# Dense FFN gate and up in two products a step instead of three

**Profile.** How to read it: one execution, slowest core, us unless ns; L and a number is a source line. 1 busy time by engine, 2 the same in 40 slices (tenths; PEclk the granted TensorE clock), 3 DMA queues, 4 the chain that set the end, 5 groups by cost and what they waited for, 6 DMA issues and landing times.

```text
span 1576.5 us, 24077 instructions
## 1 busy us (share of the span) xinstructions
PE 1552.0 (98%) x9052; PEld 1357.9 (86%) x9052; DVE 1200.1 (76%) x1079; ACT 976.0 (62%) x972; POOL 82.5 (5%) x82
## 2 busy tenths in 40 slices
PE   7999999999999999999999999999999999999998
PEld 7999999899998999999788888888888888888886
DVE  5586675555445487675789998989989899898996
ACT  4563545544445564645577777777777777677774
POOL 3012100000000112100000000000000000000000
PEclk9999999999999999999999999999999999999999
DMA  7334553554554334555479998899989999899993
GB/s 273 134 117 172 191 189 145 178 189 185 186 187 160 108 134 160 187 189 213 160 270 373 365 358 340 343 371 357 365 328 349 375 358 367 327 349 373 348 374 128
DMA packets 57236, 404.98 MB, mean 257 GB/s; under 512 B 6848, under 2 KB 6976, under 8 KB 8656
## 3 DMA queue, kind: packets, MB, share of 16 engines
q1 hardware_dynamic: 56016, 399.77, 67.5%
q0 software_dynamic: 1152, 4.26, 0.9%
HBM read 402.96 MB, written 1.05 MB: 256 GB/s over the span
## 4 chain that ended last, share of the span: by engine, by line
PE 94%; DVE 3%; ACT 2%; issue 1%; DMA 0%; DVEq 0%; SPq 0%; POOL 0%; ACTq 0%
PE ps L1589 29%; PE ps L1591 28%; PE ps L1590 28%; PE ps L2143 1%; PE ps L1656 1%; PE ps L1860 1%; ACT whi L889 1%; DVE wlo L981 1%; PE ps L1776 0%; ACT whi L501 0%; DVE wlo L1490 0%; PE ps L1672 0%; DMA h<-x 0%; PE ps L1922 0%; PE ps L2104 0%
## 5 line engine op out<-in xcount | busy, mean ns | idle before, releaser
L1490 DVE TENSOR_TENSOR wlo<-raw_e,whi 128x2048 fp32r<-128x2048 f32 x261 | 597.6, 2292 | 73.3 <-ACT whi L889 65.6
L889 ACT ACTIVATE whi<-raw_e 128x2048 fp32r<-128x2048 f32 x261 | 499.3, 1914 | 56.2 <-PE ps L1591 43.4
L981 DVE TENSOR_TENSOR wlo<-raw,whi 128x2048 fp32r<-128x2048 f32 x113 | 266.7, 2364 | 134.8 <-ACT whi L501 134.5
L501 ACT ACTIVATE whi<-raw 128x2048 fp32r<-128x2048 f32 x113 | 216.3, 1915 | 103.8 <-PE ps L1591 103.0
L1589 PE MATMUL ps<-whi,xn_r 128*128 128x512 f32 x696 | 278.6, 400 | 0.6 <-issue 0.6
L1591 PE MATMUL ps<-wlo,xn_r 128*128 128x512 f32 x696 | 272.3, 391 | 0.0
L1590 PE MATMUL ps<-whi,o_both 128*128 128x512 f32 x696 | 271.3, 390 | 0.0
L1589 PE MATMUL ps<-u_hi,whi 128*128 128x256 f32 x912 | 260.4, 286 | 0.5 <-DVE wlo L981 0.5
L1590 PE MATMUL ps<-u_hi,wlo 128*128 128x256 f32 x912 | 258.0, 283 | 0.0
L1591 PE MATMUL ps<-u_lo,whi 128*128 128x256 f32 x912 | 257.9, 283 | 0.0
L1589 PEld LDWEIGHTS ps<-u_hi,whi 128*128 128x128 f32 x912 | 174.8, 192 | 5.9 <-issue 3.1
(11 more groups left out here) (334 smaller groups left out, 2022.9 us busy)
## 6 DMA issues: line engine op xcount, KB each, us to landing
raw_e<-units SPq DMA_DIRECT2D x264, 1024.0 KB, 4.9
raw<-units SPq DMA_DIRECT2D x115, 1024.0 KB, 4.9
xtok<-mem POOLq DMA_DIRECT2D x2, 1024.0 KB, 5.5
xc<-gain_rows POOLq DMA_DIRECT2D x4, 512.0 KB, 6.4
h<-x SPq DMA_DIRECT2D x2, 512.0 KB, 4.6
out<-xn SPq DMA_DIRECT2D x1, 512.0 KB, 2.7
out<-xn SPq DMA_DIRECT2D x2, 256.0 KB, 2.6
wdt<-w_dt SPq DMA_DIRECT2D x1, 64.0 KB, 5.1
```

What stands on the lines that cost most here:

```text
L501: act.activation(whi[:, u % HL, :], raw_at(u), ACT.Copy).then_inc(hi_made, 1)
L889: act.activation(whi[:, (MOE0 + j) % HL, :], raw_e[:, (RAW + j) % RAW_E, :], ACT.Copy).then_inc(hi_made, 1)
L981: dve.tensor_tensor(out=wlo[:, u % HL, :], in0=raw_at(u), in1=whi[:, u % HL, :].bitcast(F32), op=ALU.subtract).then_inc(lo_made, 1)
L1490: dve.tensor_tensor(out=wlo[:, (MOE0 + j) % HL, :], in0=raw_e[:, (RAW + j) % RAW_E, :], in1=whi[:, (MOE0 + j) % HL, :].bitcast(F32), op=AL ...
```

**Timings so far.**

| | before |
|---|---|
| median of 3 runs | 1577.47 us (1577.28, 1577.47, 8829.29) |
| profiled execution | 1578.19 us, span 1576.5 us |
| granted TensorE clock | 0.999 |
| busy: TensorE, VectorE, ScalarE | 1552.0, 1200.1, 976.0 us |
| chain that ended last | PE 94%, DVE 3%, ACT 2%, issue 1% |
| ScalarE split of a unit, mixing and dense FFN (L501) | 113 times, mean 1915 ns |
| VectorE split of a unit, mixing and dense FFN (L981) | 113 times, mean 2364 ns |

**Task.**

```python
D_MODEL = 1024; SEQ = 256; D_FF = 2816
def swiglu(u, w_gate, w_up, w_down):
    return (jax.nn.silu(u @ w_gate) * (u @ w_up)) @ w_down
...
u = rmsnorm(h, norm_ffn[i])
if i % 2 == 0:
    h = h + swiglu(u, ffn_w_gate[j], ffn_w_up[j], ffn_w_down[j])
```

**Modification.** The high and low tokens `u_hi` and `u_lo` become two halves of one buffer `u_both`. In gate and up of chunks 1 to 10, one product of `whi` with both halves (512 columns) writes a whole bank: `whi*u_hi` left, `whi*u_lo` right; `wlo*u_hi` is added to the left half (256 columns). Gate now has banks 2 and 3, up has 0 and 1, in each chunk. The two halves are added outside: ScalarE copies the right half to SBUF, VectorE adds the left half; ScalarE then takes silu of the gate in SBUF, and VectorE multiplies by the up. The turned activations of chunk 0 go to bank 1 instead of 0. All else is as before.

```diff
@@ -160,8 +160,8 @@
         whi = sb("whi", [P, HL, UNIT], F32R)
         wlo = sb("wlo", [P, HL, UNIT], F32R)
 
-        u_hi = sb("u_hi", [P, KD, S], F32R)
-        u_lo = sb("u_lo", [P, KD, S], F32R)
+        u_both = sb("u_both", [P, 2, KD, S], F32R)
+        u_hi, u_lo = u_both[:, 0], u_both[:, 1]
         m_hi = sb("m_hi", [P, KD, S], F32R)
         m_lo = sb("m_lo", [P, KD, S], F32R)
         o_hi = sb("o_hi", [P, 4, S], F32R)
@@ -296,6 +296,8 @@
             ("xs_ps", "xs_max", "xs_exp", "xs_p", "xp_turned", "xp_out", "xo_ps", "xo_hi", "xo_lo"))
         gu_ps, f_silu, f_act, f_hi, f_lo = (sem(n) for n in
             ("gu_ps", "f_silu", "f_act", "f_hi", "f_lo"))
+        gate_ps, f_gate_lo, f_gate, f_up_lo, f_up = (sem(n) for n in
+            ("gate_ps", "f_gate_lo", "f_gate", "f_up_lo", "f_up"))
         r_ps, r_mask, r_exp, r_rank, r_done, r_twice, ut_hi = (sem(n) for n in
             ("r_ps", "r_mask", "r_exp", "r_rank", "r_done", "r_twice", "ut_hi"))
         sel_made, selT_ps, selT_out, ue_ps, ue_hi_out, ue_lo_out = (sem(n) for n in
@@ -818,19 +820,41 @@
                         if t == 0:
                             feed(FFN0 + 3)
                     act.wait_ge(f_turn, 1)
-                    act.activation(hT_hi[:, 0, :, :], ps[:, 0, :].rearrange("p (f s) -> p f s", f=2),
+                    act.activation(hT_hi[:, 0, :, :], ps[:, 1, :].rearrange("p (f s) -> p f s", f=2),
                                    ACT.Copy).then_inc(f_hi, 2)
 
+                    def gate_low(c, f):
+
+                        if f == 0:
+                            act.wait_ge(gate_ps, c)
+                        else:
+                            act.wait_ge(unit_used, FFN0 + 3 * c)
+                        act.wait_ge(f_act, 2 * c - 1 + f)
+                        act.activation(sg[:, f, :], ps[:, 2 + f, S:2 * S], ACT.Copy).then_inc(f_gate_lo, 1)
+
+                    def up_low(c, f):
+
+                        if f == 0:
+                            act.wait_ge(gu_ps, c + 1)
+                        else:
+                            act.wait_ge(unit_used, FFN0 + 3 * c + 1)
+                        act.wait_ge(f_lo, 2 * c - 1 + f)
+                        act.activation(act_f[:, f, :], ps[:, f, S:2 * S], ACT.Copy).then_inc(f_up_lo, 1)
+
+                    def gate_silu(c, f):
+
+                        act.wait_ge(f_gate, 2 * c - 1 + f)
+                        act.activation(sg[:, f, :], sg[:, f, :], ACT.Silu).then_inc(f_silu, 1)
+
                     for c in range(1, CH):
-                        for f in range(2):
-                            n = 2 * c + f
-                            feed(FFN0 + up_unit(c) + 2)
-                            if f == 0:
-                                act.wait_ge(gu_ps, c + 1)
-                            else:
-                                act.wait_ge(unit_used, FFN0 + up_unit(c) + 1)
-                            act.wait_ge(f_act, n - 1)
-                            act.activation(sg[:, f, :], ps[:, n % 4, 0:S], ACT.Silu).then_inc(f_silu, 1)
+                        feed(FFN0 + 3 * c + 1)
+                        gate_low(c, 0)
+                        gate_low(c, 1)
+                        feed(FFN0 + 3 * c + 2)
+                        gate_silu(c, 0)
+                        up_low(c, 0)
+                        gate_silu(c, 1)
+                        up_low(c, 1)
                         if c >= 2:
                             act.wait_ge(unit_used, FFN0 + down_unit(c - 2) + 1)
                         for f in range(2):
@@ -1359,16 +1383,22 @@
                         if t == 0:
                             feed(FFN0 + 3)
                     dve.wait_ge(f_hi, 2)
-                    dve.tensor_tensor(out=hT_lo[:, 0, :, :], in0=ps[:, 0, :].rearrange("p (f s) -> p f s", f=2),
+                    dve.tensor_tensor(out=hT_lo[:, 0, :, :], in0=ps[:, 1, :].rearrange("p (f s) -> p f s", f=2),
                                       in1=hT_hi[:, 0, :, :].bitcast(F32), op=ALU.subtract).then_inc(f_lo, 2)
                     for c in range(1, CH):
+                        feed(FFN0 + 3 * c + 1)
                         for f in range(2):
-                            n = 2 * c + f
-                            feed(FFN0 + up_unit(c) + 2)
-                            dve.wait_ge(f_hi, n - 1)
-                            dve.wait_ge(f_lo, n - 1)
-                            dve.wait_ge(f_silu, n + 1)
-                            dve.tensor_tensor(out=act_f[:, f, :], in0=sg[:, f, :], in1=ps[:, n % 4, S:2 * S],
+                            dve.wait_ge(f_gate_lo, 2 * c - 1 + f)
+                            dve.tensor_tensor(out=sg[:, f, :], in0=sg[:, f, :], in1=ps[:, 2 + f, 0:S],
+                                              op=ALU.add).then_inc(f_gate, 1)
+                        feed(FFN0 + 3 * c + 2)
+                        for f in range(2):
+                            dve.wait_ge(f_up_lo, 2 * c - 1 + f)
+                            dve.tensor_tensor(out=act_f[:, f, :], in0=act_f[:, f, :], in1=ps[:, f, 0:S],
+                                              op=ALU.add).then_inc(f_up, 1)
+                            dve.wait_ge(f_up, 2 * c - 1 + f)
+                            dve.wait_ge(f_silu, 2 * c + f + 1)
+                            dve.tensor_tensor(out=act_f[:, f, :], in0=act_f[:, f, :], in1=sg[:, f, :],
                                               op=ALU.mult).then_inc(f_act, 1)
                         for f in range(2):
                             dve.wait_ge(f_hi, 2 * c + f + 1)
@@ -1590,6 +1620,16 @@
                 pe.matmul(o, a_lo, b_hi, start=False, stop=False)
                 return pe.matmul(o, a_hi, b_lo, start=False, stop=stop)
 
+            def two(o, k, w_hi, w_lo, both, hi):
+
+                def wide(stop):
+                    return pe.matmul(o.rearrange("p (a s) -> p a s", a=2), w_hi, both[:, :, k, :], start=(k == 0), stop=stop)
+
+                if k < KD - 1:
+                    wide(False)
+                ins = pe.matmul(o[:, 0:S], w_lo, hi[:, k, :], start=False, stop=False)
+                return wide(True) if k == KD - 1 else ins
+
             def w(buf, u, k, c, n, width):
 
                 return buf[:, u % HL, k * width + c:k * width + c + n]
@@ -1981,22 +2021,25 @@
                     every_token(0, FFN0, 1, range(4)).then_inc(unit_used, 1)
                     every_token(0, FFN0, 1, range(4, 8)).then_inc(unit_used, 1)
 
-                    def gate_up(unit, c, which, first_use, slot, par):
+                    def gate_up(unit, c, which, first_use, slot):
 
 
                         pe.wait_ge(lo_made, unit + 1)
                         for f in range(2):
-                            if which == 0 and not first_use:
-                                pe.wait_ge(f_act, 2 * c - 3 + f)
+                            if not first_use:
+                                pe.wait_ge(f_up if which else f_gate, 2 * c - 3 + f)
+                            elif which and f == 0:
+                                pe.wait_ge(f_act, 1)
+                            elif which:
+                                pe.wait_ge(f_lo, 2)
+                            o = ps[:, f if which else 2 + f, :]
                             for k in range(KD):
                                 a = k * 256 + P * f
-                                ins = three(ps[:, 2 * par + f, S * which:S * which + S],
-                                            whi[:, slot, a:a + P], wlo[:, slot, a:a + P],
-                                            u_hi[:, k, :], u_lo[:, k, :], k == 0, k == KD - 1)
-                            if which:
-                                ins.then_inc(unit_used if f else gu_ps, 1)
-                            elif f:
+                                ins = two(o, k, whi[:, slot, a:a + P], wlo[:, slot, a:a + P], u_both, u_hi)
+                            if f:
                                 ins.then_inc(unit_used, 1)
+                            else:
+                                ins.then_inc(gu_ps if which else gate_ps, 1)
 
                     def down_tile(unit, c, parity, slot, start, stop, t):
 
@@ -2022,16 +2065,16 @@
                         pe.wait_ge(f_act, 2)
                         for f in range(2):
                             for t in range(NT):
-                                ins = pe.transpose(ps[:, 0, S * f + P * t:S * f + P * t + P], act0[:, t, P * f:P * f + P],
+                                ins = pe.transpose(ps[:, 1, S * f + P * t:S * f + P * t + P], act0[:, t, P * f:P * f + P],
                                                    ident[:, :])
                         ins.then_inc(f_turn, 1)
 
                     def next_chunk(c):
 
-                        gate_up(FFN0 + 3 * c + 2, c + 1, 0, c == 0, (FFN0 + 3 * c + 2) % HL, (c + 1) % 2)
+                        gate_up(FFN0 + 3 * c + 2, c + 1, 0, c == 0, (FFN0 + 3 * c + 2) % HL)
                         if c == 0:
                             turn_chunk_0()
```

(6 more changed lines are left out.)

**After the run.** The edit hardly moved the run time (+0.18%).

| | before | after |
|---|---|---|
| median of 19 runs | 1577.46 us | 1579.93 us (1578.56 to 1582.97) |
| ratio, 95% interval | 1 | 1.0018 (1.001 to 1.0025) |
| profiled execution | 1578.19 us, span 1576.5 us | 1579.16 us, span 1577.4 us |
| granted TensorE clock, profiled | 0.999 | 0.999 |
| TensorE busy, instructions | 1552.0 us, x9052 | 1549.8 us, x8732 |

The change made the kernel slower by 2.5 us, where 4 us of gain were forecast. (One run of before in 19 took 8829 us and one 3987 us; medians and ratios are not moved by them.

A forecast was written before the change was run, and what follows sets the result against it. TensorE alone was taken to bound the dense FFN of layer 0; 320 groups saving 0.0133 us each gave 4.3 us, less 0.1 us for the last chunk, so 1573.3 us was likeliest, range 1571.5 to 1577.5 us.

The forecast's parts named there:

- the whole gain of the dense FFN comes off the kernel's time: Layer 0's dense FFN, chunks 1 to 10: the 4.3 us saved on TensorE were taken as all on the path.
- 4.3 us of gain: Gate and up products of chunks 1 to 10: 320 groups, each saving 0.0133 us on TensorE.
- 0.1 us for the last chunk: Last dense FFN chunk: the add puts about 0.5 us into a chain that just fits 2.7 us; 0.1 us taken off.
- TensorE alone sets the pace in the dense FFN: Layer 0, chunks 1 to 10: TensorE busy 130 of 130 us, VectorE 63 and ScalarE 55, so only TensorE's work counts.
- one product less saves its fixed 13.3 ns: Gate and up, each group: three 256-column products (0.360 us) become one of 512 and one of 256 (0.347 us).
- the added copies and adds cost nothing: Dense FFN: 40 ScalarE copies and 40 VectorE adds, about 0.4 us each, under 4 us a chunk on half-idle engines.
- The way to no gain that was named, 1578 us: Dense FFN: two-run reads cost 14 ns or more a product, or copies and adds delay TensorE 0.5 us a chunk.

**Why the prediction was wrong.**

**The outcome and its main cause.** The kernel became 2.5 us slower (1577.46 to 1579.93 us) though its dense FFN became 2.4 us faster. The change adds 60 instructions to ScalarE's program, and with them ScalarE's loop over expert pairs, in layer 1 and not touched by the diff, moves to a place where each of its two jumps back waits for code: 4.9 and 5.1 us from the branch to the next instruction, where it was 0.27 and 0.24 us. ScalarE is 62% busy, but the first thing that it does after the jump is to copy gathered tokens out of PSUM; VectorE waits for that copy and TensorE for VectorE, so TensorE stood for 1.8 and 2.0 us. Forty idle instructions more on ScalarE in the changed kernel took the waits away, and the kernel ran in 1575.2 us, 4.7 us less; the same forty in the kernel before brought them about (4.7 us a jump, 1581.3 us against 1577.3 us beside it), and ten did not (1577.1 us).

**What the wait is.** The records show it as a fetch of instructions: 4.7 to 5.6 us from the branch to the next instruction where instructions are fetched in each pass of the loop, 0.24 to 0.27 us where none are. The Trainium skill, "Runtime: NRT & Kernel Launch", section "Instruction fetch mechanics", says that engines hold a small part of their program, refilled in blocks in order, and that "a taken branch whose target isn't in the current 2-page window forces a DMA fetch of the target page before execution can continue". The traces agree with the mechanism and differ in the size of a block: the Trainium skill has 16 KiB (256 instructions), and here ScalarE's fetches are 8192 bytes and come 128 instructions apart.

**That the whole gain of the dense FFN comes off the kernel's time was the step that failed.** The sum, 4.3 us of gain less 0.1 us for the last chunk, looked only at the stretch that the diff touches and took the rest of the kernel for fixed. That TensorE alone sets the pace in the dense FFN was right (130 of 130 us busy, after as before), but the 60 instructions that the change added to ScalarE moved a later loop of that engine, and the wait for code was put at nothing without a reason. It was 3.8 us on TensorE in the trace, and it had no place among the terms or among the ways to no gain that were named. Over the whole kernel the waits cost 3.9 us between the two profiled executions of the changed kernel without and with forty idle instructions, and 4.7 us between their medians; no trace is kept of the runs that make up the rest.

**That one product less saves its fixed 13.3 ns was right in kind and too large.** The three products of a step took 359.8 ns and the forecast for two was 346.7; it is 352.3, so 7.5 ns a step were saved, 320 x 7.5 = 2.4 us in place of 4.3. The step took the distance of the down product's 512 columns (226.7) and that of the old gate and up products' 256 (120); the new ones have 234.9 and 117.4. It isn't that the wide product reads its high and low tokens in two runs 8 KB apart: with the two laid side by side in the buffer, one run of 512 columns, it was 235.0 and 117.4. Nor is it that wide and narrow products alternate: where two of the wide ones stand in a row they are 234.0 ns apart. Why this wide product is dearer than the down product's stays open.

**That the added copies and adds cost nothing was right.** ScalarE had 10.5 and VectorE 14.8 us more work in 130 us, and TensorE had no gap, nor in the last chunk, where the longer chain of 2.2 us stayed under the 2.7 us of the down products ahead of it; the 0.1 us set aside for it wasn't needed.

**The way to no gain that was named, 1578 us, came near the measured time by luck.** Its two reasons were that the wide product's two runs of tokens cost 14 ns or more, or that TensorE is held up in each chunk; with one run of tokens nothing changed, and TensorE had no gap in the chunks. The range of 1571.5 to 1577.5 us left out 1579.9. Without the waits at the jumps, 1575.2 us is what this change is worth: 2.1 us less than the kernel before on the same chip, half of the 4.2 us that were forecast.

**What to carry to other kernels.**

A gain of a few us in one stage can be lost in another that the diff doesn't touch: set the two traces side by side by the order of the products and look for the place where the lead is lost. Where an engine's program has a long loop behind written-out code, each instruction added or taken away ahead of it moves the loop against the blocks in which code is fetched, and here 30 instructions (a loop at 929 to 1238 in place of 899 to 1208) made the difference between 0.25 and 4.7 us at a jump; idle time put down to "issue" right after a branch, and a higher count of the instruction queue on the page, are its signs. Before judging a small change of instruction count, run it with some idle instructions ahead of the loop as well.

**What the runs showed of the hardware.**

- ScalarE's loop of 310 instructions jumps back in 0.24 to 0.27 us when it lies at 889-1198, 899-1208 or 989-1298 of its program, and in 4.66 to 5.6 us when it lies at 929-1238 or 949-1258. All five places fit blocks of 128 instructions that begin near 66 plus a multiple of 128 (so near 962, 1090 and 1218), of which four are held and a new one is fetched on entering the one before it: a loop within three blocks stays, one that reaches into a fourth loses its first. That is a rule read from these five and from the fetches, of 8192 bytes and 128 instructions apart; the jumps alone would also fit blocks of 256 that begin near 962 and 1218, two of them held.
- The cost of a miss is far above the fetch itself: an 8 KB fetch mostly takes 0.309 us in the records, the wait 4.7 us or more. At all six slow jumps that the traces hold, the first fetch after the branch is recorded 3.1 to 4.1 us after it, and the next instruction starts 1.5 to 1.6 us after that (in the changed kernel the first at 1168.0 us, branch at 1164.65, next instruction at 1169.53). What the first 3 to 4 us are, in a stage where the DMA engines' busy share is 0.97 (1163 to 1169 us), was not found out.
- With the waits at the jumps the timed runs mostly scatter more: over 4.4 us in 19 runs of the changed kernel and 3.9 us in 6 of the kernel before with 40 idle instructions, against 1.5 us in 10 runs of each kernel with idle instructions and no waits. But the changed kernel with one run of tokens has the waits too, and its 10 runs lie within 1.9 us.
- Products of the same size don't all cost the same: in one stretch of the changed kernel the wide product of gate and up has 234.9 ns to the next start (234.0 where another wide one follows) and the down product of 512 columns 227.0 ns; 256 columns have 117.4 ns there and 120 ns before the change. The Trainium skill, "TensorE: Matmul & The Clock Gate", section "Back-to-back issue gap", gives N=512 a sustained spacing of about 131 ns in a stream of loads and products and about 216 ns for one alone; for the split float32 operands of this kernel the trace has 227 to 235 ns, nearer to the second, and the measurement decides.
